# Block compression in fp32: pairs of 64-row matmul tiles for K and V of one position, with one full-height eviction per position

## What was changed

- Each position has one tile, K in partitions 0 to 63 and V in 64 to 127, evicted in one full-height instruction: even positions by ScalarE, odd ones by VectorE, into a ring of eight.
- The hidden matmuls take 64 rows each: for every position one from the upper and one from the lower half of that tile, with the weights laid out alike. The 16-column matmuls for the prompt's blocks do the same and have a bank each for K and V. There are twice as many matmuls, each half as deep.
- The loops of the engines are unrolled, and TensorE turns four positions, then does the hidden matmuls of the four before. The first matmul of each bank starts the accumulation, and the three clearing matmuls are gone. The prompt's blocks are evicted in two instructions instead of eight.
- The tiles lie where the first pages of the selected branch went, so the gathers and window loads for the first pair of sequences are issued at the start of the prompt stage, ahead of those of the second pair.
- Some semaphores of the projection stage are merged (left out below).

```diff
@@ -55,7 +55,7 @@
 ROWW = GL0 + 24 - KV0
 CHUNK_L = 8
 CHUNKS = BLK // CHUNK_L
-LP = CHUNK_L // 2
+RING = 8
 CHUNKF = CHUNK_L * KV
 QUAD = 4
 SLOTF = 5 * QUAD * KV
@@ -252,11 +252,11 @@
         return view(m.low[:, a:a + n] if a < LOW else m.zone[:, a - LOW:a - LOW + n], *shape)
 
     m.raw = [at(LOW, 2, CHUNKF), at(WORK + 5120, 2, CHUNKF)]
-    m.w1 = [at(WORK + 5120 * s + 2 * CHUNKF, 2, LP, HID) for s in range(2)]
-    m.blkT_p = at(PART1, 2, BLK // 2, 2 * PBLK)
-    m.blkT = [[at(PART1 + 1024 + 1024 * s + 512 * c, 512) for c in range(2)] for s in range(2)]
-    m.pe_in = at(PART1 + 3072, P)
-    m.hx = at(PART1 + 3472, 2, 2, NB_SEQ * NBLK + PBLK)
+    m.w1 = [at(WORK + 5120 * s + 2 * CHUNKF, CHUNK_L, HID) for s in range(2)]
+    m.blkp = at(0, BLK, 2 * PBLK)
+    m.blk = [at(2048 + 512 * s, 512) for s in range(RING)]
+    m.pe_in = at(WORK + 10240, P)
+    m.hx = at(LOW + 1088, 2, 2, NB_SEQ * NBLK + PBLK)
     m.ht = at(LOW, 2, 2, NB_SEQ * NBLK + PBLK)
 
     m.slot = [at(SLOTF * s + (s // 2) * (LOW - 2 * SLOTF), 5, QUAD, KV) for s in range(4)]
...
@@ -825,29 +825,32 @@
 
     pb = m.pb
     ident = const(m, "ident")
-    pe_in, pe_turned, pe_kept = sem("pe_in"), sem("pe_turned"), sem("pe_kept")
+    pe_step = sem("pe_step")
+    PE_IN, PE_TURNED, PE_KEPT = 16, 17, 18
     w1_in = [sem("w1_in0"), sem("w1_in1")]
-    kt_turned, kt_kept, pblk_turned, pblk_kept = (
-        sem("kt_turned"), sem("kt_kept"), sem("pblk_turned"), sem("pblk_kept"))
-    blk_turned, blk_kept, hid_done = sem("blk_turned"), [sem("blk_kept_k"), sem("blk_kept_v")], sem("hid_done")
+    kt_turned, kt_kept, pblk_turned, pblk_step = (
+        sem("kt_turned"), sem("kt_kept"), sem("pblk_turned"), sem("pblk_step"))
+    PBLK_KEPT = 2
+    blk_turned, blk_act, blk_dve, hid_done, phid = (
+        sem("blk_turned"), sem("blk_act"), sem("blk_dve"), sem("hid_done"), sem("phid"))
     hx_ready, gelu, gtanh, kc_mm, kc_kept = (
         sem("hx_ready"), sem("gelu"), sem("gtanh"), sem("kc_mm"), sem("kc_kept"))
     NBT = NB_SEQ * NBLK
+    GROUP = 4
+    pe_bias = lambda l: m.peT[:, l:l + 1]
 
     with nc.Block() as block:
         @block.sync
         def _(sp):
-            sp.dma_start(m.pe_in[0:BLK, :], m.cmp_pe[0].rearrange("l c d -> l (c d)")).then_inc(pe_in, 16)
+            sp.dma_start(m.pe_in[0:BLK, :], m.cmp_pe[0].rearrange("l c d -> l (c d)")).then_inc(pe_step, 16)
             for ck in range(CHUNKS):
                 s = ck % 2
                 if ck >= 2:
-                    sp.wait_ge(hid_done, 2 * LP * (ck - 1))
+                    sp.wait_ge(hid_done, CHUNK_L * (ck - 1))
                 for c in range(2):
-                    sp.dma_start(m.w1[s][:, c, :, :],
-                                 m.cmp_w1[0, c].rearrange("(k a q) d h -> k (q d) a h", k=CHUNKS, q=2)[ck])\
+                    sp.dma_start(m.w1[s][HD * c:HD * c + HD, :, :],
+                                 m.cmp_w1[0, c, CHUNK_L * ck:CHUNK_L * ck + CHUNK_L].rearrange("l d h -> d l h"))\
                       .then_inc(w1_in[s], 16)
-            for b in range(2):
-                load_window(sp, m, b, b, sems)
 
         @block.gpsimd
         def _(pool):
@@ -855,30 +858,30 @@
                 if ck >= 2:
                     pool.wait_ge(blk_turned, CHUNK_L * (ck - 1))
                 load_chunk(pool, m, sems, ck)
-                if ck >= CHUNKS - 4:
-                    for e in range(2):
-                        load_pages(pool, m, 0, e, ck - (CHUNKS - 4), sems)
 
         @block.scalar
         def _(act):
             for br in range(2):
                 act.wait_ge(kt_turned, br + 1)
                 act.activation(m.kT[:, br, 0:SEQ], pb[4 + br][:, :], ACT.Copy).then_inc(kt_kept, 1)
-            act.wait_ge(pe_turned, 1)
-            act.activation(m.peT[:, :], pb[7][:, 0:BLK], ACT.Copy).then_inc(pe_kept, 1)
+            act.wait_ge(pe_step, PE_TURNED)
+            act.activation(m.peT[:, :], pb[7][:, 0:BLK], ACT.Copy).then_inc(pe_step, 1)
             act.wait_ge(kt_turned, 3)
             act.activation(m.kT[:, :, SEQ:TOK], pb[6][:, 0:2 * NS].rearrange("p (b t) -> p b t", b=2), ACT.Copy)\
                .then_inc(kt_kept, 1)
-            act.wait_ge(pe_kept, 1)
-            with act.Fori(0, CHUNKS // 2) as it:
-                for v in range(2 * CHUNK_L):
-                    lo = HD * (v % 2)
-                    act.wait_ge(blk_turned, it * (2 * CHUNK_L) + v + 1)
-                    act.activation(m.blkT[(v // 2) % 2][0][lo:lo + HD, :], pb[4 + v % 4][0:HD, :], ACT.Identity,
-                                   bias=m.peT[0:HD, bass.ds(it * (2 * CHUNK_L) + v, 1)]).then_inc(blk_kept[0], 1)
+            act.wait_ge(pe_step, PE_KEPT)
+            for l in range(0, BLK, 2):
+                act.wait_ge(blk_turned, l + 1)
+                if l >= RING:
+                    act.wait_ge(hid_done, l - RING + 1)
+                act.activation(m.blk[l % RING][:, :], pb[4 + l % 4][:, :], ACT.Identity, bias=pe_bias(l))\
+                   .then_inc(blk_act, 1)
+            act.wait_ge(phid, 1)
+            for c in range(2):
+                last = act.activation(m.hx[:, c, :, NBT:NBT + PBLK],
+                                      pb[2 + c][:, 0:16].rearrange("p (g n) -> p g n", g=2), ACT.Copy)
+            last.then_inc(phid, 1)
             act.wait_ge(hid_done, BLK)
-            act.activation(m.hx[:, :, :, NBT:NBT + PBLK],
-                           pb[2][:, 0:32].rearrange("p (c g n) -> p c g n", c=2, g=2), ACT.Copy)
             for c in range(2):
                 act.activation(m.hx[:, c, :, 0:NBT].rearrange("p g (h n) -> p h g n", h=2),
                                pb[c][:, :].rearrange("p (h g n) -> p h g n", h=2, g=2), ACT.Copy)\
@@ -891,25 +894,19 @@
 
         @block.vector
         def _(dve):
-            dve.wait_ge(pe_kept, 1)
+            dve.wait_ge(pe_step, PE_KEPT)
             for g in range(2):
                 dve.wait_ge(pblk_turned, g + 1)
-                for c in range(2):
-                    for par in range(2):
-                        lo, hi = HD * c, HD * par
-                        src = pb[g][lo:lo + HD, :].rearrange("p (b l q) -> p b l q", b=PBLK, q=2)[:, :, :, par]
-                        dst = m.blkT_p[hi:hi + HD, c, :, PBLK * g:PBLK * g + PBLK].rearrange("p l b -> p b l")
-                        pe_b = m.peT[lo:lo + HD, :].rearrange("p (l q) -> p l q", q=2)[:, :, par]
-                        last = dve.tensor_tensor(dst, src, pe_b.unsqueeze(1).broadcast_to([HD, PBLK, BLK // 2]),
-                                                 ALU.add)
-                last.then_inc(pblk_kept, 1)
-            with dve.Fori(0, CHUNKS // 2) as it:
-                for v in range(2 * CHUNK_L):
-                    lo = HD * (v % 2)
-                    dve.wait_ge(blk_turned, it * (2 * CHUNK_L) + v + 1)
-                    dve.tensor_scalar(m.blkT[(v // 2) % 2][1][lo:lo + HD, :], pb[4 + v % 4][HD:P, :],
-                                      m.peT[HD:P, bass.ds(it * (2 * CHUNK_L) + v, 1)], None, ALU.add)\
-                       .then_inc(blk_kept[1], 1)
+                dve.tensor_tensor(m.blkp[:, :, PBLK * g:PBLK * g + PBLK].rearrange("p l b -> p b l"),
+                                  pb[g][:, :].rearrange("p (b l) -> p b l", b=PBLK),
+                                  m.peT[:, :].unsqueeze(1).broadcast_to([P, PBLK, BLK]), ALU.add).then_inc(pblk_step, 1)
+            for l in range(1, BLK, 2):
+                dve.wait_ge(blk_turned, l + 1)
+                if l >= RING:
+                    dve.wait_ge(hid_done, l - RING + 1)
+                dve.tensor_scalar(m.blk[l % RING][:, :], pb[4 + l % 4][:, :], pe_bias(l), None, ALU.add)\
+                   .then_inc(blk_dve, 1)
+            dve.wait_ge(phid, 2)
 
             for c in range(2):
                 dve.wait_ge(hx_ready, c + 1)
@@ -937,8 +934,8 @@
                 for i in range(PTILES):
                     last = pe.transpose(pb[4 + br][:, P * i:P * i + P], keys(m, i, br), ident)
                 last.then_inc(kt_turned, 1)
-            pe.wait_ge(pe_in, 16)
-            pe.transpose(pb[7][:, 0:BLK], m.pe_in[0:BLK, :], ident[0:BLK, 0:BLK]).then_inc(pe_turned, 1)
+            pe.wait_ge(pe_step, PE_IN)
+            pe.transpose(pb[7][:, 0:BLK], m.pe_in[0:BLK, :], ident[0:BLK, 0:BLK]).then_inc(pe_step, 1)
             for br in range(2):
                 last = pe.transpose(pb[6][:, NS * br:NS * br + NS], keys(m, PTILES, br, NS), ident[0:NS, 0:NS])
             last.then_inc(kt_turned, 1)
@@ -946,43 +943,48 @@
                 for i in range(PTILES):
                     last = pe.transpose(pb[g][:, P * i:P * i + P], m.rowsT[:, i, P * g:P * g + P], ident)
                 last.then_inc(pblk_turned, 1)
-            pe.wait_ge(pblk_kept, 2)
-            pe.wait_ge(pe_kept, 1)
-            pe.wait_ge(kt_kept, 3)
-            for n in range(3):
-                pe.matmul(pb[n][:, :], m.zeros[0:1, 0:P], m.zeros[0:1, P:P + 512], start=True, stop=True)
-
```

(96 more changed lines are left out.)

## What the kernel has to compute

```python
def compress_blocks(kv, pe, w1, w2):
    B, L = kv.shape[:2]
    blocks = kv.reshape(B, L // BLK, BLK, N_KV, 2, HEAD_DIM) + pe[:, None]
    hid = jax.nn.gelu(jnp.einsum('bnlgcd,cldh->bngch', blocks, w1))
    return jnp.einsum('bngch,chd->bngcd', hid, w2)
...
    past_c = cache_cmp[page_table].reshape(B, past, N_KV, 2, HEAD_DIM)
    comp = jnp.concatenate([compress_blocks(past_c, cmp_pe, cmp_w1, cmp_w2),
                            compress_blocks(jnp.pad(kv_c, pad_new), cmp_pe, cmp_w1, cmp_w2)], axis=1)
```

## The kernel as it stood

| | |
|---|---|
| measured | 954.63 us, median of 3 (948.02 to 954.99) |
| profiled execution | 951.2 us, span 949.4 us |
| TensorE busy | 872.4 us (92%), weight loads 766.6 us (81%) |
| VectorE busy | 440.8 us (46%) |
| ScalarE busy | 335.1 us (35%) |
| GpSimd busy | 120.3 us (13%) |
| hidden matmuls of 128x512, line 977 | 128 instructions, 70.6 us |
| V evictions, line 910 | 64 of 64x512, 48.4 us, mean 756 ns |
| K evictions, line 877 | 64 of 64x512, 43.6 us, mean 681 ns |
| compression stage | about 122 to 244 us, its loop 132 to 233 us |
| 183 to 208 us, inside the loop | TensorE busy 24.64 of 25 us, granted clock 1.00, DMA share 0.81 |
| 132 to 158 us, start of the loop | TensorE busy 26.00 of 26 us, granted clock 0.90 |

### Profiler output for the unedited kernel

How to read it: one execution, slowest core, us unless ns; L and a number is a source line. 1 busy time by engine, 2 the same in 40 slices (tenths; PEclk the granted TensorE clock), 3 DMA queues, 4 the chain that set the end, 5 groups by cost and what they waited for, 6 DMA issues and landing times.

```text
span 949.4 us, 15754 instructions
## 1 busy us (share of the span) xinstructions
PE 872.4 (92%) x6263; PEld 766.6 (81%) x6263; DVE 440.8 (46%) x969; ACT 335.1 (35%) x594; POOL 120.3 (13%) x119
## 2 busy tenths in 40 slices
PE   5999969998689877899799999999999999999994
PEld 4999946665455454656699999999999999999994
DVE  5426435444566757556523743234333343334324
ACT  7501034444245556545423432123311341123202
POOL 0000001330433442552022000000000000000000
PEclk8999979999698997999899999999999999999997
DMA  8923046782500001542622222112222222222002
GB/s 279 350 74 117 12 135 222 279 292 91 221 2 0 0 13 66 208 166 91 181 89 89 90 89 70 58 55 83 88 88 88 88 88 88 88 88 88 0 0 100
DMA packets 48769, 102.51 MB, mean 108 GB/s; under 512 B 7498, under 2 KB 19166, under 8 KB 46429
## 3 DMA queue, kind: packets, MB, share of 16 engines
q1 hardware_dynamic: 41821, 68.47, 21.3%
q0 software_dynamic: 6912, 33.56, 9.4%
HBM read 97.61 MB, written 8.53 MB: 112 GB/s over the span
## 4 chain that ended last, share of the span: by engine, by line
PE 49%; DVE 1%; ACT 1%; issue 0%; DVEq 0%; ACTq 0%
PE bank L1916 49%; DVE low L1903 1%; ACT low L1829 0%; DVE wl L1842 0%; PE bank L1958 0%; ACT wh L1785 0%; ACT small L1835 0%; DVE small L1900 0%; DVE hT L1880 0%; DVE hT L1855 0%; DVE xl L1859 0%; ACT low L1799 0%; DVE xl L1848 0%; ACT xh L1801 0%; DVEq L1740 0%
## 5 line engine op out<-in xcount | busy, mean ns | idle before, releaser
L1916 PE MATMUL bank<-xh,wh 128*128 128x288 f32 x640 | 137.9, 297 | 4.3 <-DVE xl L1848 3.9
L1916 PE MATMUL bank<-xl,wh 128*128 128x288 f32 x640 | 137.5, 297 | 0.0
L1916 PE MATMUL bank<-xh,wl 128*128 128x288 f32 x640 | 137.5, 297 | 0.0
L1785 ACT ACTIVATE wh<-low 128x1024 fp32r<-128x1024 f32 x72 | 75.2, 1052 | 121.3 <-PE bank L1916 121.0
L1916 PE MATMUL bank<-ah,wh 128*128 128x288 f32 x512 | 109.7, 296 | 0.0
L1916 PE MATMUL bank<-al,wh 128*128 128x288 f32 x512 | 109.6, 296 | 0.0
L1916 PE MATMUL bank<-ah,wl 128*128 128x288 f32 x512 | 109.6, 296 | 0.0
L1916 PEld LDWEIGHTS bank<-xh,wh 128*128 128x128 f32 x640 | 103.8, 190 | 4.9 <-DVE wl L1842 4.1
L1916 PEld LDWEIGHTS bank<-xh,wl 128*128 128x128 f32 x640 | 103.7, 190 | 0.0
L1916 PEld LDWEIGHTS bank<-xl,wh 128*128 128x128 f32 x640 | 103.7, 190 | 0.0
L1880 DVE TENSOR_TENSOR hT<-bank,hT 128x288 f32<-128x288 f32 x64 | 26.3, 452 | 139.0 <-PE bank L1916 139.0
(11 more groups left out here) (313 smaller groups left out, 1316.6 us busy)
## 6 DMA issues: line engine op xcount, KB each, us to landing
low<-in_w_up SPq DMA_DIRECT2D x8, 2048.0 KB, 8.9
low<-in_w_down SPq DMA_DIRECT2D x8, 2048.0 KB, 7.8
zone<-in_cmp_w SPq DMA_DIRECT2D x16, 256.0 KB, 8.4
o_swin<-in_state_win SPq DMA_DIRECT2D x8, 504.0 KB
px<-in_x_prompt SPq DMA_DIRECT2D x4, 512.0 KB, 5.0
u_raw<-in_w_in SPq DMA_DIRECT2D x1, 2048.0 KB, 9.9
q_raw<-in_w_in SPq DMA_DIRECT2D x1, 2048.0 KB, 10.2
low<-in_state_win SPq DMA_DIRECT2D x4, 512.0 KB
```

Source lines behind the costliest of these rows:

```text
L1785: act.activation(wcols(m.wh, i), raw_cols(i), ACT.Copy).then_inc(wh_ready, 1)
L1916: last = pe.matmul(out(i, hf), w[wi], half(x[:, k, :], hf), start=first and part == 0, stop=end and part == 2)
```

## Forecast, written ahead of the run

TensorE was taken to set the pace in the compression loop, about 101 us for 32 pairs. The sum was 954.6 - 1.5 (loop edges) - 3.5 (earlier start) + 6 (late gathers) = 955.6 us, range 945 to 970.

## Measured

Slower: a run takes 1.2% more time than it did.

The changed kernel takes 963.57 us, median of 4 runs (961.46 to 964.11), against 952.83 us before (948.02 to 954.99, 4 runs). The medians lie 10.7 us apart. The ratio is 1.0124, with a 95% interval of 1.0094 to 1.0153, so the kernel is 1.2% slower. This lies in the range of the prediction (945 to 970 us), but clear of its likeliest time of 955.6 us, and in the part (slower by over 1%) to which it gave a chance of 0.28.

A forecast was written before the change was run, and what follows sets the result against it.

The forecast's parts named there:

- the loop 1.5 us shorter: Compression loop on TensorE: stays near 101 us, perhaps 1.5 us less because the loop edges go.
- its start 3.5 us gained: Start of compression: TensorE needn't wait for VectorE or clear banks; 3.5 of 5.9 us counted as gained.
- the prompt 6 us lost: Prompt stage: eight gathers moved behind compression delay GpSimd's first scaling by 7.2 us; about 6 us reach the end.
- weight loads that might run one after another: Small 16-column matmuls: weight loads not overlapping between tiles add 0.22 us on each of 64 positions, 14 us, making 970 us.
- compression, forecast 5.0 us shorter: Compression stage: 1.5 us saved without loop edges and 3.5 us gained at its start.
- this risk: Start of compression: first weights and second chunk of pages may arrive late, so only 3.5 of 5.9 us is counted.
- two half-height tiles cost what one full-height one did: Hidden matmuls: two half-height tiles run together, so a position with K and V costs about one full-height round, 1.08 us.
- the fewer evictions: Compression loop: evictions hide behind TensorE, so halving their number frees VectorE and ScalarE but shortens nothing by itself.

## Afterwards

### Why the prediction was right in its range, and where it was off

The forecast was 955.6 us, from three terms: the loop 1.5 us shorter, its start 3.5 us gained, the prompt 6 us lost. That is 1.0 us more than the time before; measured were 10.7 us more, 963.57 against 952.83 us, 1.2% slower. The main cause is that page gathers which the kernel before issued during compression now stand on GpSimd ahead of the first work of the prompt stage. The smaller cause is that compression didn't get shorter.

That the time lies in the range is in part luck. The slow side of the range was there for weight loads that might run one after another, at 14 us, and these cost nothing; what filled it were other costs, two of which the forecast had put too low and one not at all.

**The main cause: late gathers, right in mechanism, too small in size.** The forecast said that the eight page gathers, moved behind compression, would hold back GpSimd's first scaling by 7.2 us, and that 6 us would reach the end. The scaling came 7.3 us later in its stage (20.75 against 13.43 us), and the prompt stage became 8.6 us longer, 118.4 against 109.9 us. In the kernel before, the moved gathers alone made the stage 118.1 us long and took 960.29 against 951.18 us (ratio 1.0076, interval 1.0050 to 1.0102). With the gathers put back into compression, and everything else of the change kept, the first scaling came 9.8 us sooner (10.9 us into the stage) and the kernel took 953.38 us, ratio 1.0023 (0.9993 to 1.0054), against 1.0124. So 7 to 10 of the 11 to 12 us lost are these gathers: about 1.25 us of GpSimd each, in front of work that TensorE waits for. The forecast let 1.2 us of the delay vanish on the way to the end, without a row that showed it. Nothing vanished: the stage grew by the 7.3 us and 1.2 us more. What these are wasn't isolated. A likely part is TensorE's clock behind the wait: the first 16 matmuls on the turned probabilities took 1.98 us at the lower level, where the kernel before ran them in 1.10 us. That TensorE also opened the stage at the lower level in the changed kernel is not the reason, as with the gathers moved alone it opened it at full clock and the stage was as long.

**The step that failed: compression, forecast 5.0 us shorter, came out 3.95 us longer** (125.68 against 121.73 us). Its parts:

- The early start was there, and larger than counted: the first transposes of the loop came 5.2 us sooner in the stage. The forecast allowed for 3.5 us.
- It was given back by the first weights. The forecast named this risk and took off 2.4 us; TensorE waited 4.5 us, until 136.9 us, and then ran its first group of four positions mostly at the lower clock level, in 7.64 instead of 4.53 us. The cause of the wait is shared DMA: with the 2 MB gather of the second chunk held until the weights had landed, they landed 5.4 us after issue instead of 12.6, TensorE didn't idle before its first matmul, compression took 121.7 us again, and the kernel 956.52 us (ratio 1.0048). Loads into 64 partitions aren't slow by themselves.
- The loop was to lose 1.5 us and gained 3.1 us. The forecast had the saving at the loop's edges, which came out at 2.4 us (4 x (24.93 - 8 x 3.04), where 24.93 us is one pass of the old loop over eight pairs and 3.04 us a pair inside it; the forecast's 3.2 us for a pair counted 1.04 us for transposes behind which the next matmul starts after 0.87). It did not have what each round from full-height transposes to half-height tiles and back costs, 0.35 us, sixteen times 5.6 us. With groups of two positions and no bank waits the added cost was again 0.34 us per round, so twice as much in the loop. The Trainium skill, page "TensorEngine Tiling (Array Packing)", section "Key Properties", says that "Changing tiling mode (not just tile) drains the TensorE". By that rule, the trace agrees: the cost stands at each change of mode and at no other matmul.
- From the loop's first transpose to ScalarE's first eviction of its results the stage grew by 9.1 us (101.96 us, 132.20 to 234.16, against 111.03 us, 127.89 to 238.92): 4.5 us of wait, 3.1 us of rounds, and some 1.5 us of lower clock, beyond what the start had of it before. Less the 5.2 us of the early start, that is the 3.95 us to within 0.1.

**What held: two half-height tiles cost what one full-height one did.** The forecast read this from the prompt's score matmuls and put 1.08 us on a position; the trace has 1.08 us. Put on the same 64 rows, the same instructions took 2.17 us per position and the kernel 1042.42 us (one run). The same page and section of the Trainium skill says that different tiles can run weight loads and matmuls in parallel, and this pair of numbers agrees, as both hold the weight loads and the small matmuls too. So the slower end that the forecast feared most, 14 us of weight loads in sequence, did not happen.

**What the fewer evictions gave: no time.** VectorE and ScalarE were freed of 27.5 and 21.4 us, and TensorE still set the pace, as the forecast said.

With the gathers back and the second chunk of rows behind the weights, the kernel with the new compression took 950.21 us against 951.44 us, ratio 0.998 (0.9951 to 1.0009). The new matmuls and evictions come out neutral; the loss came from the gathers that were moved with them and from the weights that arrived late. The traces say the same by stage. The prompt took 118.1 to 118.4 us in three kernels with the late gathers (the changed one, the one with the second chunk held back, the kernel before with only the gathers moved) and 105.3 to 109.9 us in three without. With the new matmuls, compression took 125.7 and 124.1 us where the weights shared the DMA engines with the second chunk, and 121.7 and 120.4 us where they didn't. The savings don't add up to the microsecond: 9.6 us for the gathers and 7.2 us for the order of the second chunk make 16.8 us, and both together gave back 13.7 us (ratio 1.0124 to 0.998); each of these is a difference of two ratios and known to some 4 us either way, so whether they overlap is open.

### What to carry to other kernels

When a new buffer takes the place of a prefetch target, cost the issuing of the prefetches where they land: here sixteen at 1.25 us of GpSimd stood in front of the first work of a stage, and the whole delay reached the end. An engine made ready earlier gains only as much as its first input does, so look at what else is in the DMA engines at that moment. Half-height tiles on different rows come free as a pair, but group them, since each switch to full height and back cost 0.35 us.

### What the hardware showed that was not expected

- Changing between full-height transposes and 64-row tiles cost 0.35 us per round trip, in groups of four positions and in groups of two (0.34 us). About 0.15 us of it came on the way to the transposes and 0.19 us on the way back.
- The first 512 KB of weights took 12.6 us beside 2 MB of gathers and at most 5.4 us without them.
- After 4.5 us of waiting for weights TensorE ran the next group of positions mostly at the lower clock level, granted 0.50 from 137 to 142 us, and took 3.1 us more for it. With no wait at this place the granted clock was 1.00 (130 to 136 us).
